# Seven more split gate products in each ConvFFN, with the convolution's taps summed in PSUM and its gap filled by ScalarE

### What does this kernel compute?

```python
def conv_ffn(h, past_f, w_up, conv_w, w_down):
    z = h @ w_up
    g, up = jnp.split(z, 2, axis=-1)
    gc, new_past_f = causal_dwconv(g, past_f, conv_w)      # width 3
    return (jax.nn.silu(gc) * up) @ w_down, new_past_f
...
    h = rmsnorm(x, norm_ffn[l])
    y, pf = conv_ffn(h, past_f[l], w_up[l], conv_f_w[l], w_down[l])
    x = x + y
```

### Which lines change?

In each ConvFFN the gate products of units 2, 5, 8, 11, 14, 17 and 20 become split products: TensorE does the high parts of g and up and then their low parts, ScalarE makes one more `w_hi` and one more copy, VectorE one more `w_lo` and an addition before the eviction. The sum of the taps moves from `conv_out` in SBUF to the PSUM bank that the first mixer's convolution had. The gap of two columns is written by two ScalarE activations of one column each. In the down products VectorE reads both halves from PSUM, and ScalarE's copies of them are gone. The up products of the first ConvFFN are computed with 138 columns instead of 136, since g and up now share `x_split`.

```diff
@@ -70,7 +70,7 @@
 
 NORM_AT = {1: 0, 2: 2, 3: 4, 4: LEAD}
 
-SPLIT_AT = {1: NORM_AT[2], 2: NORM_AT[2], 3: NORM_AT[4]}
+SPLIT_AT = {1: NORM_AT[1], 2: NORM_AT[2], 3: NORM_AT[3]}
 
 _SIZES = [("gain", 5 * KD), ("flag", 1), ("lead", 1), ("conv_a_w", 4 * TAPS), ("conv_a_b", 4), ("ln_a_g", 4), ("ln_a_b", 4),
           ("state_a", 4 * HIST), ("conv_f_w", 2 * FF * 3), ("state_f", 2 * FF * 2), ("conv_c_w", KD * 3),
@@ -136,13 +136,22 @@
 
 
 SPLIT_KINDS = ("up", "down", "hx", "bg")
+SPLIT_GATES = (2, 5, 8, 11, 14, 17, 20)
+
+
+def is_split(key):
+
+    return key[0] in SPLIT_KINDS or key[0] == "g" and key[2] in SPLIT_GATES
+
+
 W_SCALE, H_SCALE = 2.0 ** 18, 2.0 ** -6
 SUM_SCALE = 1 / (W_SCALE * H_SCALE)
 F16_MAX = 65504.0
-SPLIT_PRODUCTS = [key for key in ORDER if key[0] in SPLIT_KINDS]
+SPLIT_PRODUCTS = [key for key in ORDER if is_split(key)]
 SPLIT_SLABS = sorted({t // 8 for key in SPLIT_PRODUCTS
                       for t in range(FIRST_TILE[key], FIRST_TILE[key] + K_TILES[key[0]])})
 SPLIT = {n: s for s, n in enumerate(SPLIT_SLABS)}
+LOW_PRODUCTS = [key for key in SPLIT_PRODUCTS if key[0] != "down"]
 SPLIT_DEPTH = 5
 
 HIGHS_AHEAD, LOWS_AHEAD = 4, 2
@@ -231,7 +240,14 @@
 
 def base(*key):
 
+    if key[0] == "up":
+        return NORM_AT[2 * key[1] + 1]
     return NORM_AT[2] if key[0] == "bg" else begin(*key)
+
+
+def gaps(q):
+
+    return 2 * min(q + 1, FF) + min(max(q + 1 - FF, 0), KD) + 2 * max(q + 1 - FF - KD, 0)
 
 
 def done(*key):
@@ -350,6 +366,10 @@
 
             at = (q % DEPTH3) * CIN_PITCH + SEG_A
             return conv_in[:, at:at + 2 * LAST_STEP].rearrange("p (s n) -> p s n", s=2)[:, :, 0:2]
+
+        def conv_psum(q):
+            at = q % 2 * CHAIN_PITCH
+            return psum[:, CONV_BANK, at:at + C_OUT]
 
         def chains(job):
 
@@ -705,10 +725,17 @@
                 lows(up, x16, range(KD), half_there)
                 rms(norm, frames(NORM_AT[norm]))
                 for j in range(1, FF):
-                    product(("g", l, j), main(NORM_AT[norm]), T - NORM_AT[norm])
+                    gate, up = ("g", l, j), ("up", l, j)
+                    if is_split(gate):
+                        highs(gate, x_split, range(KD))
+                        highs(up, x_split, range(KD))
+                        lows(gate, x16, range(KD))
+                        lows(up, x16, range(KD))
+                        continue
+                    product(gate, main(NORM_AT[norm]), T - NORM_AT[norm])
                     if j == 1:
                         spread("rms%d" % norm)
-                    split_product(("up", l, j), x_split, x16)
+                    split_product(up, x_split, x16)
 
                 first, second = ("down", l, 0), ("down", l, 1)
                 hidden_split, hidden_half = hidden_there(l)
@@ -857,21 +884,29 @@
                 nc.scalar.activation(a_gate[:, c, SEG_A:T], conv0[:, c, A_COLS - SEG_B:A_COLS], ACT.Silu,
                                      scale=cst("ln_a_g", c), bias=cst("ln_a_b", c)).then_inc(a_out, 1)
 
-            def read_low(*key, scale=1.0):
-
-                i = SPLIT_PRODUCTS.index(key)
+            def read_low(*key):
+
+                i = LOW_PRODUCTS.index(key)
 
                 if i >= 2:
-                    act.wait_ge(evacuated, emptied(*SPLIT_PRODUCTS[i - 2]))
+                    act.wait_ge(evacuated, emptied(*LOW_PRODUCTS[i - 2]))
                 act.wait_ge(tile_done, done(*key))
                 n, skip = T - base(*key), begin(*key) - base(*key)
-                nc.scalar.activation(low_sum[:, i % 2, skip:n], psum[:, bank(*key), n + skip:2 * n], ACT.Copy,
-                                     scale=scale).then_inc(low_read, 1)
-
-            def tap0(q, weight, first):
-
-                act.wait_ge(gap_ready, q + 1)
-                nc.scalar.activation(conv_out[:, q % DEPTH3, first:C_OUT], cin(q)[:, first:C_OUT], ACT.Identity,
+                nc.scalar.activation(low_sum[:, i % 2, skip:n], psum[:, bank(*key), n + skip:2 * n], ACT.Copy).then_inc(low_read, 1)
+
+            def gap(l, j):
+
+                act.wait_ge(evacuated, emptied("g", l, j))
+                own, at = cin(UNIT0[l] + j), 2 * (FF * l + j)
+                for i in range(2):
+                    nc.scalar.activation(own[:, 2 + SEG_A + i:3 + SEG_A + i], own[:, SEG_A + i:1 + SEG_A + i],
+                                         ACT.Identity, scale=cst("flag", 0),
+                                         bias=cst("state_f", at + i)).then_inc(gap_ready, 1)
+
+            def tap0(q, weight, first, out):
+
+                act.wait_ge(gap_ready, gaps(q))
+                nc.scalar.activation(out[:, first:C_OUT], cin(q)[:, first:C_OUT], ACT.Identity,
                                      scale=weight).then_inc(first_tap, 1)
 
             def hidden_high(l, j):
@@ -892,8 +927,6 @@
                         if m == 0:
                             hidden_high(key[1], FF - 1)
                         split_highs(*key, m)
-                        if norm < 4 or m < KD - 1:
-                            read_low(*key, m, scale=SUM_SCALE)
                     if norm == 3 and m in FIRST_SPLITS:
                         split_high(first_highs(1)[FIRST_SPLITS.index(m)])
                     if m == 0:
@@ -921,14 +954,21 @@
                     split_high(s)
                 for j in range(FF):
                     q = UNIT0[l] + j
-                    tap0(q, cst("conv_f_w", 3 * (FF * l + j)), begin("up", l, j))
+                    if j in SPLIT_GATES:
+                        read_low("g", l, j)
+                    if FF * l + j >= 2:
+                        act.wait_ge(silu_done, FF * l + j - 1)
+                    gap(l, j)
+                    tap0(q, cst("conv_f_w", 3 * (FF * l + j)), begin("up", l, j), conv_psum(q))
                     read_low("up", l, j)
+                    if j in SPLIT_GATES:
+                        split_highs("g", l, j)
                     act.wait_ge(conv_done, q + 1)
 
                     if q >= DEPTH3:
                         act.wait_ge(result_ready, q - DEPTH3 + 1)
                     first = begin("up", l, j)
-                    nc.scalar.activation(silu[:, q % DEPTH3, first:C_OUT], conv_out[:, q % DEPTH3, first:C_OUT],
+                    nc.scalar.activation(silu[:, q % DEPTH3, first:C_OUT], conv_psum(q)[:, first:C_OUT],
                                          ACT.Silu).then_inc(silu_done, 1)
                     if j:
                         hidden_high(l, j - 1)
@@ -956,7 +996,7 @@
                 split_highs("hx", c)
                 read_low("hx", c)
                 split_highs("bg", c)
-                tap0(UNIT_C + c, cst("conv_c_w", 3 * c), begin("bg", c))
+                tap0(UNIT_C + c, cst("conv_c_w", 3 * c), begin("bg", c), conv_out[:, (UNIT_C + c) % DEPTH3, :])
                 read_low("bg", c)
             act.wait_ge(result_ready, UNIT_C + KD)
             act.dma_start(c_state, new_c[:]).then_inc(stored, 16)
@@ -1340,7 +1380,7 @@
             def taps_and_factor(q, weight, scale, *key):
 
                 o = begin(*key)
-                out = conv_out[:, q % DEPTH3, o:C_OUT]
+                out = (conv_psum(q) if key[0] == "up" else conv_out[:, q % DEPTH3, :])[:, o:C_OUT]
                 dve.wait_ge(first_tap, q + 1)
                 n = step(dve.scalar_tensor_tensor(out, cin(q)[:, 1 + o:1 + C_OUT], weight(1), out, ALU.mult, ALU.add))
                 own = factor[:, q % DEPTH3, o:T]
@@ -1383,10 +1423,11 @@
             def read_split(*key):
 
                 out = read(*key)
-                i = SPLIT_PRODUCTS.index(key)
-
+                n, skip = T - base(*key), begin(*key) - base(*key)
+                if key[0] == "down":
+                    return out[:, skip:n], out[:, n + skip:2 * n]
+                i = LOW_PRODUCTS.index(key)
                 dve.wait_ge(low_read, i + 1)
-                n, skip = T - base(*key), begin(*key) - base(*key)
                 return out[:, skip:n], low_sum[:, i % 2, skip:n]
 
             def scaled_split(out, *key):
@@ -1419,7 +1460,7 @@
                     high, low = read_split("down", l, m)
                     n = step(dve.scalar_tensor_tensor(own, high, SUM_SCALE, own, ALU.mult, ALU.add))
                     dve.wait_ge(dve_step, n)
-                    dve.tensor_tensor(own, own, low, ALU.add).then_inc(evacuated, 1)
+                    dve.scalar_tensor_tensor(own, low, SUM_SCALE, own, ALU.mult, ALU.add).then_inc(evacuated, 1)
                     if m and norm < 4:
                         x_half(norm, m - 1)
                 if norm < 4:
@@ -1433,18 +1474,25 @@
                     unit_free(q)
                     out = read("g", l, j)
                     o = begin("g", l, j)
-                    dve.tensor_tensor(cin(q)[:, 2 + o:2 + SEG_A], out[:, 0:SEG_A - o], r[:, o:SEG_A],
-                                      ALU.mult).then_inc(evacuated, 1)
-                    dve.tensor_tensor(cin(q)[:, C_B:CIN], out[:, SEG_A - o:T - o], r[:, SEG_A:T],
```

(18 more changed lines are left out.)

### Where does the old version spend its time?

The page is one execution under the profiler, slowest core; times in us unless marked ns, Lnnn a source line. Parts: engine busy times, 40 slices in busy tenths (PEclk is TensorE's granted clock), DMA queues, the critical chain, the costliest instruction groups (busy, mean ns, idle before and its releaser), DMA issues.

```text
span 356.5 us, 8930 instructions; the slowest of 8 cores (353.6 to 356.5 us)
## 1 busy us (share of the span) xinstructions
PE 345.6 (97%) x3124; PEld 329.5 (92%) x3124; DVE 281.5 (79%) x734; ACT 216.7 (61%) x491; POOL 158.3 (44%) x350
## 2 busy tenths in 40 slices
PE   7999999989999999999999999999999999999993
PEld 7995599979999999999999999999999999998992
DVE  4298985348988889889995898573999899889982
ACT  4187724853665665678984453184566656669850
POOL 1259971444732432331324544463784536560210
PEclk9999999979999999999999999999999999999997
DMA  7999999975999999999999999879999999999101
GB/s 191 316 334 332 341 330 319 342 255 201 280 282 312 274 325 324 315 342 343 336 320 315 328 313 313 307 217 306 369 327 313 319 309 325 315 301 331 71 2 62
DMA packets 30174, 103.00 MB, mean 289 GB/s; under 512 B 4561, under 2 KB 5457, under 8 KB 30033
## 3 DMA queue, kind: packets, MB, share of 16 engines
q1 hardware_dynamic: 28224, 100.49, 87.1%
q10 hardware_dynamic: 1906, 1.95, 2.0%
HBM read 101.58 MB, written 0.84 MB: 287 GB/s over the span
## 4 chain that ended last, share of the span: by engine, by line
PE 83%; DVE 7%; issue 4%; DMA 2%; POOL 1%; ACT 1%; SPq 0%; POOLq 0%; DVEq 0%; ACTq 0%
PE psum L502 39%; PE psum L518 23%; PE psum L532 11%; DVE late L1320 5%; PE psum L631 4%; PE psum L565 4%; DMA ring<-slabs 2%; PE psum L582 1%; POOL sumsq L1060 1%; DVE x_all L1420 1%; PE psum L648 1%; DVE x L1358 1%; ACT w_hi L835 0%; POOL x_split L1069 0%; SPq L457 0%
## 5 line engine op out<-in xcount | busy, mean ns | idle before, releaser
L502 PE MATMUL psum<-xg,ring 128*128 128x138 f32 (+3 forms) x1024 | 137.3, 288 | 0.8 <-DMA ring<-slabs 0.5
L502 PEld LDWEIGHTS psum<-xg,ring 128*128 128x128 f32 x1024 | 128.0, 192 | 2.3 <-DMA ring<-slabs 1.0
L1320 DVE SCALAR_TENSOR_TENSOR late<-ring,w_hi 128x1024 f16<-128x1024 f32 x104 | 128.1, 1252 | 0.0
L835 ACT ACTIVATE w_hi<-ring 128x1024 fp32r<-128x1024 f32 x104 | 106.1, 1046 | 0.0
L518 PE MATMUL psum<-x_split,w_hi 128*128 128x272 f32 (+1 forms) x480 | 75.8, 299 | 1.2 <-POOL x_split L1069 1.2
L518 PEld LDWEIGHTS psum<-x_split,w_hi 128*128 128x128 f32 x480 | 63.7, 190 | 1.6 <-ACT w_hi L835 1.1
L1076 POOL TENSOR_TENSOR result<-silu,factor 128x104 f32<-128x104 f32 (+1 forms) x44 | 19.2, 436 | 78.2 <-ACT silu L931 68.6
L518 PE MATMUL psum<-hidden,w_hi 128*128 128x272 f32 (+1 forms) x352 | 50.5, 293 | 0.0
L518 PEld LDWEIGHTS psum<-hidden,w_hi 128*128 128x128 f32 x352 | 45.3, 189 | 0.0
L874 ACT ACTIVATE conv_out<-conv_in,const 128x136 f32<-128x136 f32 (+1 forms) x52 | 20.9, 401 | 34.8 <-DVE conv_in L1337 33.6
L532 PE MATMUL psum<-x,late 128*128 128x136 f16 (+1 forms) x480 | 39.6, 225 | 0.0
(11 more groups left out here) (118 smaller groups left out, 422.0 us busy)
## 6 DMA issues: line engine op xcount, KB each, us to landing
ring<-slabs SPq DMA_DIRECT2D x184, 512.0 KB, 7.1
late<-slabs SPq DMA_DIRECT2D x4, 512.0 KB, 19.7
mix_w<-mix ACTq DMA_DIRECT2D x1, 828.0 KB
hv<-xv_in SPq DMA_DIRECT2D x1, 768.0 KB, 12.4
x_all<-x_in SPq DMA_DIRECT2D x4, 168.0 KB, 3.6
ln_v_rows<-lnv ACTq DMA_DIRECT2D x1, 384.0 KB, 7.7
y<-hv SPq DMA_DIRECT2D x1, 268.0 KB, 2.1
const<-consts ACTq DMA_DIRECT2D x1, 258.0 KB, 8.7
```

Source lines behind the costliest of these rows:

```text
L502: last = nc.tensor.matmul(psum[:, bank(*key), 0:n], tile(FIRST_TILE[key] + k), rhs(k), start=k == 0, stop=k == ks - 1)
L835: nc.scalar.activation(w_hi[:, s % SPLIT_DEPTH, :], slab(n), ACT.Copy, scale=W_SCALE).then_inc(w_hi_ready, 1)
L1320: dve.scalar_tensor_tensor(w_lo[:, i, :], slab(SPLIT_SLABS[s]), W_SCALE, w_hi[:, i, :].bitcast(F32), ALU.mult, ALU.subtract).then_inc(w_lo ...
```

### What were the times without the change?

| | |
|---|---|
| time, median of 3 | 359.12 us (357.66 to 360.84) |
| the profiled execution: its time, its span | 358.62 us, 356.5 us |
| busy share of the span | PE 97%, PEld 92%, DVE 79%, ACT 61%, POOL 44% |
| DMA | 103.00 MB, mean 289 GB/s |
| ScalarE copies of a product's second half (L868) | 75, 277 ns each |
| first tap (L874) | 52, 401 ns each |
| second tap (L1345), third tap (L1350) of a unit | 381 ns (all units), 397 ns (units at 240 to 310 us) |

### Did it help?

The edit cost 6.6% of the run time.

| | before | after |
|---|---|---|
| time, median | 359.49 us | 382.84 us |
| ratio, 95% interval | | 1.066 (1.061 to 1.071) |
| profiled execution: time, span | 358.62, 356.5 us | 384.06, 381.8 us |
| busy: PE, DVE, ACT | 97%, 79%, 61% | 90%, 75%, 66% |
| first ConvFFN, first to last third tap | 69.2 us | 81.1 us |

The account below looks back on a forecast made before the run. The prediction took TensorE to bound both ConvFFNs before, and VectorE, waiting on ScalarE's copy, to be slower after. It summed 359 + 18 for the units - 1.5 for the down products to about 375 us, 8 in 10 between 366 and 381.

Parts of the forecast that it names:

- TensorE saves 0.23 us per split gate, so three units need 9.83 us: ConvFFN units on TensorE: a split gate product takes 1.56 instead of 1.79 us; three units 9.83 instead of 10.06 us.
- VectorE's work rises to 10.1 us for three units, more than TensorE needs: ConvFFN units on VectorE: 8.97 us plus low part 1.28 and addition 0.28, less 0.13 per gap fill, is 10.1 us.
- VectorE idles about 1.4 us at ScalarE's copy in every third unit: Split gate's eviction: ScalarE's copy stands behind silu, hidden high part and a slab's high part, so VectorE waits about 1.4 us.
- The gap on ScalarE delays the first tap by 0.3 to 0.45 us, which costs little: Gap activations on ScalarE, ConvFFN units: first tap 0.3 to 0.45 us later, of little cost behind VectorE's low part.
- Three units come to 11.3 to 11.6 us: Group of three ConvFFN units with one split gate: predicted to last 11.3 to 11.6 us instead of 10.06.
- 1.25 to 1.55 us more per group in the second ConvFFN and 1.2 in the first, over 14 groups about 18 us: Both ConvFFNs: added time per group of three units, predicted to sum to about 18 us over 14 groups.
- The down products give 1 to 2 us back: Down products, where VectorE is nearly full: losing the wait for ScalarE's copy was to save 1 to 2 us.
- Taps in PSUM change little: Convolution taps summed in PSUM instead of SBUF: predicted to change little, with no size given.

### Why the forecast named the main cause and gave too small a loss

The change made the kernel 6.6% slower (359.5 to 382.8 us, ratio 1.061 to 1.071). The main cause is the place of one short ScalarE instruction. A unit of a ConvFFN is a gate and an up product; in a group of three units one has a split gate. VectorE can evict a split gate only after ScalarE has copied the product's second half, and ScalarE does this behind a 1.05 us high part of a weight slab; VectorE stands still 1.43 us at it, once in each group. Second to it are the two gap activations, 0.67 us ahead of the first tap. With the copy put ahead of the high part, the kernel took 369.2 us; with the gap put back on VectorE alone, 374.5 us; with both, 361.5 us; with no split gates and all else of the change, 359.1 us. With the copy put still earlier and the gap back, it took 357.2 us.

The length of a group is taken from the starts of VectorE's third tap, its last addition to a unit's convolution. Point by point:

- **TensorE saves 0.23 us per split gate, so three units need 9.83 us.** Right in kind, low in size. With the copy early and the gap back, TensorE was full again and three units took 9.69 us instead of 10.07 in the second ConvFFN, 10.00 instead of 10.28 in the first. The high parts of gate and up, 16 matmuls in a row, and then the low parts took 3.01 us (288.14 to 291.15 us), a plain gate with a split up product 3.35 us: 0.34 us saved, where two split products priced one by one at 1.56 us gave 0.23. In the changed kernel nothing of it arrived.
- **VectorE's work rises to 10.1 us for three units, more than TensorE needs.** This term was too high. Three units went through in 9.69 us once the copy came early, with all of that work in them. With the gap on VectorE and the copy late they took 11.00 us, of which 1.43 us were the wait, so the work is about 9.6 us. The 2.99 us per unit had been read from one (280.83 to 283.82 us) in which the low part took 1.46 us, and the added low part was priced at 1.28 us, the mean of a stretch in which some took 1.4 to 1.5 us; most take 1.21.
- **VectorE idles about 1.4 us at ScalarE's copy in every third unit.** Measured: 1.43 us. Moving the copy by one place in ScalarE's order removed 0.95 us from that unit and 13.6 us from the kernel.
- **The gap on ScalarE delays the first tap by 0.3 to 0.45 us, which costs little.** Wrong. The two activations took 0.67 us, and with the gap put back the kernel was 8.3 us faster. Behind the low part there was no slack left: in the changed kernel the second tap began 0.03 us after the first tap's end even in the units where no wait was listed, and in the third unit of a group VectorE waited 0.58 us. The Trainium skill, "ScalarE: Activation LUTs", section "What ACT_TABLE_LOAD costs", prices an activation with immediates at 186 ns plus 0.833 ns a column, adds about 93 ns per pointer operand and lets successive ones overlap by as much. That makes, as an estimate from the page's figures, 373 ns for one column with scale and bias from memory, and 0.65 us for two; the trace agrees, with a median of 375 ns for one and 0.65 to 0.67 us for two.
- **Three units come to 11.3 to 11.6 us.** Measured: 11.61 us in the second ConvFFN and 11.65 in the first, at and above the upper end. The work was put about 0.5 us too high and the gap's wait of 0.6 us at next to nothing, and by luck the two errors nearly cancelled in this term.
- **1.25 to 1.55 us more per group in the second ConvFFN and 1.2 in the first, over 14 groups about 18 us.** This is the step that failed: it measured 24.7 us, above all because of the length before that the new one was set against. It took 10.06 us and 3 x 3.43 us as the length of every group before. But in the kernel before, the first five or six units of each ConvFFN last only 2.7 to 2.97 us, as VectorE, late from the norm, catches up while TensorE is ahead. The first three third taps of the second ConvFFN (core 4) are 2.73 and 2.69 us apart, and VectorE has no wait listed between them:

```profile
247.83 0.35 DVE L1350 SCALAR_TENSOR_TENSOR conv_out<-conv_in,const,conv_out 128x136 f32<-128x136 f32 x1
...
250.56 0.34 DVE L1350 SCALAR_TENSOR_TENSOR conv_out<-conv_in,const,conv_out 128x136 f32<-128x136 f32 x1
...
253.25 0.52 DVE L1350 SCALAR_TENSOR_TENSOR conv_out<-conv_in,const,conv_out 128x136 f32<-128x136 f32 x1
```

  From first to last third tap the ConvFFNs took 69.2 and 67.7 us, 9.89 and 9.67 us for three units. In the changed kernel VectorE and ScalarE are the slower pair from the start, and only one unit is short. The ConvFFNs took 81.1 and 80.5 us: 24.7 us more instead of 18. Of these, 7 x (11.61 - 10.07) + 7 x (11.65 - 10.28) = 20.4 us are the longer groups and 4.3 us the lost catching up. With the true length before, the middle of the forecast group length, 11.45 us, would have given 23.4 us more in the ConvFFNs and about 381 us for the kernel, and its upper end, 11.6 us, about 383 us.
- **The down products give 1 to 2 us back.** Right. From the last third tap of the first ConvFFN to the first third tap of the second mixer the change saved 1.2 us (43.99 to 42.77), and from the last one of the second ConvFFN to the end 0.7 us. In the kernel with the split gates alone, which keeps ScalarE's copies there, the first of these stretches took 44.0 us as before.
- **Taps in PSUM change little.** Too low: they save about 4 us. In the changed kernel this was not taken back alone. Between two kernels that both have the gap on VectorE and the copy late, three units took 11.30 us with taps in SBUF and 11.00 us with taps in PSUM, in the first ConvFFN 11.30 and 11.05, together about 4 us over 14 groups. A third tap that overlapped GpSimd's subtraction took 0.56 us with its sum in SBUF and 0.34 us with it in PSUM. Here the Trainium skill's "SBUF — State Buffer" page, section "Who interferes with whom", says that a VectorE instruction with two SBUF inputs contends with a GpSimd instruction that reads SBUF, and one with at most one SBUF input, outside the two-port modes, does not; the trace agrees.

Against 18 us forecast for the units the kernel lost 24.7, and so the time, 382.8 us, lay 2 us above the range of 366 to 381 us.

### What carries over to other kernels?

When an engine gets a new short instruction on which another one waits, its place in that engine's order matters more than its length: here one place behind a 1.05 us instruction cost 13.6 us, and a place one wait earlier still made a change that lost 6.6% into one that gained 0.7% (with the gap back on VectorE). Find such a place by following a whole turn, from VectorE's result through ScalarE and back, with every engine assumed late, and price a piece of work that moves to another engine (the gap) by how long instructions take there, not by how little data it touches. And set the new period of a stage against the stage's whole length before, not against its steady period: a stage that begins with catching up is shorter than its steady units say, and loses the catching up as well when the units become longer.

### What did the runs show of the hardware?

A one-column activation with scale and bias from memory is as long as one of 136 columns with only the scale from there. Groups of ScalarE in the changed kernel, core 4, 280 to 330 us (busy us, mean ns of one):

```profile
L902 ACT ACTIVATE conv_in<-conv_in,const 128x1 f32<-128x1 f32 x26 | 8.7, 378 | 5.0 <-DVE conv_in L1484 5.0
L909 ACT ACTIVATE psum<-conv_in,const 128x136 f32<-128x136 f32 x13 | 4.9, 378 | 0.4
...
L895 ACT ACTIVATE low_sum<-psum 128x134 f32<-128x134 f32 x17 | 4.5, 266 | 0.0
```

The one-column gap has a scale and a bias from memory, goes from SBUF to SBUF and takes 378 ns; the tap of 136 columns has only the scale from memory and writes PSUM, 378 ns too; the copy of 134 columns from PSUM with nothing from memory takes 266 ns. No run varies the operands at the same length, so how much of this is theirs is not shown here. On VectorE, with the gap put back there, it took 0.22 to 0.28 us for both columns in the second ConvFFN (0.41 us once), and 0.13 to 0.20 us from its start to the next instruction's (0.33 us that once).

GpSimd's copy of four columns (`new_f`) took 0.18 or 0.19 us where no low part of VectorE's ran, and 1.18 to 1.25 us wherever one did; the low part has two SBUF inputs. Both examples are from the changed kernel:

```profile
300.84 0.19 POOL L1117 COPY new_f<-conv_in 128x4 f32<-128x4 f32 x1
...
306.32 1.21 DVE L1360 SCALAR_TENSOR_TENSOR late<-ring,w_hi 128x1024 f16<-128x1024 f32 x1
306.33 1.25 POOL L1117 COPY new_f<-conv_in 128x4 f32<-128x4 f32 x1
```
